# A layer of differential attention and gated recurrence: head 0's gates per channel block, one weight unit for both gates of a head

**Trace summary.** The page is one execution under the profiler, slowest core; times in us unless marked ns, Lnnn a source line. Parts: engine busy times, 40 slices in busy tenths (PEclk is TensorE's granted clock), DMA queues, the critical chain, the costliest instruction groups (busy, mean ns, idle before and its releaser), DMA issues.

```text
span 526.7 us, 8818 instructions; the slowest of 8 cores (520.1 to 526.7 us)
## 1 busy us (share of the span) xinstructions
PE 478.5 (91%) x3224; PEld 428.2 (81%) x3224; DVE 335.1 (64%) x488; ACT 239.9 (46%) x334; POOL 93.3 (18%) x84
## 2 busy tenths in 40 slices
PE   0797489799999999999999999998999999989777
PEld 0775369688989888989999999996888888879767
DVE  1477997577776799778485757475654212486864
ACT  2576834734425453364073544265332202557651
POOL 0200420000000000000459772324000000034230
PEclk9998689989999999999999999999999999989898
DMA  7999328845544645457505050500225052877950
GB/s 219 308 273 272 102 70 246 234 126 182 153 137 129 193 121 160 125 183 215 160 2 161 1 161 1 161 0 2 67 94 161 18 162 81 247 230 206 266 169 21
DMA packets 80697, 76.60 MB, mean 145 GB/s; under 512 B 1360, under 2 KB 79632, under 8 KB 80656
## 3 DMA queue, kind: packets, MB, share of 16 engines
q1 hardware_dynamic: 80656, 76.05, 48.3%
HBM read 75.79 MB, written 0.26 MB: 144 GB/s over the span
## 4 chain that ended last, share of the span: by engine, by line
PE 69%; DVE 10%; DMA 6%; issue 5%; ACT 4%; SPq 3%; POOL 1%; DVEq 0%; ACTq 0%; POOLq 0%
PE PS L434 14%; PE PS L435 14%; PE PS L436 14%; PE PS L447 5%; PE PS L448 5%; DMA wraw_more<-w_mod 5%; DVE wsplit L1086 3%; SPq L414 3%; PE PS L515 3%; PE PS L499 2%; ACT wsplit L808 2%; PE PS L716 2%; PE PS L579 2%; PE PS L531 2%; PE PS L578 2%
## 5 line engine op out<-in xcount | busy, mean ns | idle before, releaser
L1086 DVE TENSOR_TENSOR wsplit<-wraw,wsplit 128x2048 fp32r<-128x2048 f32 (+1 forms) x57 | 114.9, 2024 | 43.8 <-ACT wsplit L808 42.8
L808 ACT ACTIVATE wsplit<-wraw 128x2048 fp32r<-128x2048 f32 (+1 forms) x58 | 97.3, 1679 | 16.4 <-DMA wraw<-w_in 9.6
L434 PE MATMUL PS<-hT,wsplit 128*128 128x512 f32 (+1 forms) x192 | 71.3, 372 | 6.8 <-DVE wsplit L1086 6.5
L435 PE MATMUL PS<-hT,wsplit 128*128 128x512 f32 (+1 forms) x192 | 69.7, 363 | 0.0
L436 PE MATMUL PS<-hT,wsplit 128*128 128x512 f32 (+1 forms) x192 | 69.5, 362 | 0.0
L434 PE MATMUL PS<-wsplit,hT 128*128 128x256 f32 x192 | 55.3, 288 | 0.0
L436 PE MATMUL PS<-wsplit,hT 128*128 128x256 f32 x192 | 54.3, 283 | 0.0
L435 PE MATMUL PS<-wsplit,hT 128*128 128x256 f32 x192 | 54.3, 283 | 0.0
L447 PE MATMUL PS<-wsplit,hown 128*128 128x256 f32 x192 | 47.2, 285 | 3.2 <-DVE wsplit L1086 3.2
L434 PEld LDWEIGHTS PS<-hT,wsplit 128*128 128x128 f32 x192 | 37.3, 194 | 13.3 <-issue 8.2
L448 PE MATMUL PS<-wsplit,hown 128*128 128x256 f32 x192 | 46.1, 280 | 0.0
(11 more groups left out here) (253 smaller groups left out, 1045.0 us busy)
## 6 DMA issues: line engine op xcount, KB each, us to landing
wraw<-w_in SPq DMA_DIRECT2D x35, 1024.0 KB, 6.5
wraw<-w_mod SPq DMA_DIRECT2D x10, 1024.0 KB, 10.0
wraw<-w_f SPq DMA_DIRECT2D x8, 512.0 KB, 4.3
wraw<-w_b SPq DMA_DIRECT2D x8, 512.0 KB, 4.2
xt<-tokens SPq DMA_DIRECT2D x3, 1024.0 KB, 12.3
wraw<-w_br_hgrn SPq DMA_DIRECT2D x3, 1024.0 KB, 7.4
wraw<-w_br_attn SPq DMA_DIRECT2D x3, 1024.0 KB, 6.4
wraw<-w_out SPq DMA_DIRECT2D x3, 1024.0 KB, 7.4
```

What stands on the lines that cost most here:

```text
L434: mm(dst, xh, yh, start=first, stop=False)
L435: mm(dst, xh, yl, start=False, stop=False)
L808: f(split_buffer(m)[:, 0, :, 0:w], wraw[RAW[n]][:, :, 0:w], ACT.Copy).then_inc(hi_ready, 1)
L1086: v.tensor_tensor(s[:, 1, :, 0:w], wraw[RAW[n]][:, :, 0:w], s[:, 0, :, 0:w].bitcast(F32), ALU.subtract).then_inc(lo_dve, 1)
```

**Timings so far.**

| | before |
|---|---|
| time, median of 3 runs | 524.6 us (524.22 to 524.68) |
| the profiled execution's own time | 528.24 us |
| its span, slowest core (of 520.1 to 526.7) | 526.7 us |
| TensorE busy in the span | 478.5 us (91%) |
| VectorE, ScalarE, GpSimd busy | 335.1, 239.9, 93.3 us |
| loads of 40 slices of 13.2 us each, the first four | 219, 308, 273, 272 GB/s |
| granted TensorE clock in tenths, the first eight slices | 9, 9, 9, 8, 6, 8, 9, 9 |
| a split's upper part, ScalarE, mean | 1679 ns |
| a split's lower part, VectorE, mean | 2024 ns |

**Reference program.**

```python
def _rms(u, gain):
    uf = u.astype(jnp.float32)
    y = uf * lax.rsqrt(jnp.mean(uf * uf, axis=-1, keepdims=True) + EPS)
    return (y * gain.astype(jnp.float32)).astype(u.dtype)
...
def _log_forget(a, lb):
    B, T, _ = a.shape
    f = lb + (1.0 - lb) * jax.nn.sigmoid(a.astype(jnp.float32))
    return jnp.log(f).reshape(B, T, H_HEADS, H_DK)
...
def reference(x, c, ctx, c_ctx, w_mod, b_mod, norm_gain, w_in, q_norm_gain, k_norm_gain,
...
        mod = jax.nn.silu(c) @ w_mod[l] + b_mod[l]
        shift, scale, gate = jnp.split(mod[:, None, :], 3, axis=-1)
        mod_c = jax.nn.silu(c_ctx) @ w_mod[l] + b_mod[l]
        shift_c, scale_c, gate_c = jnp.split(mod_c, 3, axis=-1)
        h = _rms(x, norm_gain[l]) * (1.0 + scale) + shift
        hc = _rms(ctx, norm_gain[l]) * (1.0 + scale_c) + shift_c
...
        q_h = jax.nn.silu(h @ _cols(W, "hgrn_q")).reshape(B, T, H_HEADS, H_DK)
        f_l = _log_forget(h @ _cols(W, "hgrn_f_fwd"), lb_f)
        b_l = _log_forget(h @ _cols(W, "hgrn_f_bwd"), lb_b)
...
        f_c = _log_forget(hc @ _cols(W, "hgrn_f_fwd"), lb_f)
        b_c = _log_forget(hc @ _cols(W, "hgrn_f_bwd"), lb_b)
...
        o_h, o_hc = _hgrn2_bidir(q_h, f_l, b_l, v_hl, q_hc, f_c, b_c, v_hc)
        y = _merge(h, W, o_a, o_h, lam_init, subln_gain[l], hgrn_norm_gain[l],
                   w_br_attn[l], w_br_hgrn[l], w_out[l])
...
        x = x + gate * y
    return x
```

**Patch.** The weights of the gates f and b of a head are laid side by side by the host (w_fb) and come as one unit of 256 columns. Head 0's unit is loaded between the fourth and the fifth modulation unit, and its gates run one channel block at a time between the modulation products, as the block's tokens become ready. The tokens' loads alternate with the first modulation loads, and the tables that are needed later are loaded behind the last modulation unit. VectorE makes both halves of all token blocks, and GpSimd only copies the core's own tokens out of them. The split of a unit and the decays of a head are now steps of the list, so their place is written out: the decays of a head run one head later, the scores two heads later. Four own products instead of seven run ahead of head 2, and eight instead of five among the key blocks. Split buffers: one for even heads' gates, one for odd heads' (and the key units), and one for the own products, apart from the first.

```diff
@@ -49,12 +49,13 @@
 
 SMALL = {}
 _at = 0
-for _n, _w in (("cc", 2 * KB), ("bm", 3 * KB), ("ng", KB), ("lb", 4 * HEADS), ("gH", 1), ("gA", 1), ("gq", 1),
-               ("gk", DH), ("ident", P), ("sel", TOK), ("cosl", 4 * DH), ("sinl", 4 * DH),
-               ("coso", TOK), ("sino", TOK), ("parts", 2), ("pairs", P), ("rot", P), ("mf", NEAR), ("mb", NEAR)):
+for _n, _w in (("cc", 2 * KB), ("bm", 3 * KB), ("ng", KB), ("lb", 4 * HEADS), ("parts", 2), ("ident", P),
+               ("gH", 1), ("gA", 1), ("gq", 1), ("gk", DH), ("sel", TOK), ("cosl", 4 * DH), ("sinl", 4 * DH),
+               ("coso", TOK), ("sino", TOK), ("pairs", P), ("rot", P), ("mf", NEAR), ("mb", NEAR)):
     SMALL[_n] = slice(_at, _at + _w)
     _at += _w
 SMALL_COLS = _at
+SMALL_FIRST = SMALL["gH"].start
 
 
 
@@ -71,75 +72,125 @@
 
 def first_steps():
 
-    steps, waiting, own = [], [], iter(units_of("hq", "q", "zH", "zA", "gA", "gH"))
+    steps, own = [], iter(units_of("hq", "q", "zH", "zA", "gA", "gH"))
+    split, waiting = iter(units_of("hq", "q", "zH", "zA", "gA", "gH")), []
 
     def step(*what):
         steps.append(what)
+
+    def flush():
         while waiting:
-            steps.append(("join",) + waiting.pop())
+            step("join", *waiting.pop())
 
     def product():
+        flush()
         what = next(own)
         step("own", *what)
         waiting.append(what)
 
-    for h in range(HEADS):
+    def split_next():
+        what = next(split, None)
+        if what is not None:
+            step("split", *what)
+
+    step("split", "fb", 1)
+    split_next()
+    step("f", 0)
+    step("b", 0)
+    step("decays_f", 0)
+    split_next()
+    step("f", 1)
+    step("b", 1)
+    step("decays_f", 1)
+    split_next()
+    product()
+    split_next()
+    product()
+    step("split", "fb", 2)
+    product()
+    product()
+    flush()
+    step("decays_b", 0)
+    split_next()
+    step("split", "fb", 3)
+    for h in range(2, HEADS):
         step("f", h)
+        flush()
+        step("scan", h - 2)
+        if h == 2:
+            step("decays_b", 1)
+        else:
+            step("decays_f", h - 1)
+            step("decays_b", h - 1)
         product()
-        if h < 2:
-            product()
+        split_next()
         step("b", h)
+        flush()
         product()
-        if h == 0:
-            product()
-        if h > 0:
-            step("scan", h - 1)
+        split_next()
+        step("split", *(("fb", h + 2) if h + 2 < HEADS else ("k", h + 2 - HEADS)))
         if h == 4:
             step("qss")
         if h == 5:
             step("qrot")
+    step("scan", HEADS - 2)
+    step("decays_f", HEADS - 1)
+    step("decays_b", HEADS - 1)
     for i in range(KBLOCKS):
         step("k", i)
+        flush()
         if i == 1:
             step("scan", HEADS - 1)
-        if i % 3 == 2:
+        if i % 3:
             product()
+            split_next()
+        if i % 3 == 2 and i < 6:
+            step("split", "k", i // 3 + 2)
         if i >= 2:
-            steps.append(("kT", i - 2))
+            step("kT", i - 2)
         if 2 <= i < 2 + LEVELS + 1:
             step("intra", i - 2)
-    product()
-    steps.append(("join",) + waiting.pop())
+    flush()
     return steps
 
 
 STEPS = first_steps()
 
-UNITS = list(MOD)
-for _s in STEPS:
-    if _s[0] in ("f", "b"):
-        UNITS.append(_s)
-    elif _s[0] == "own":
-        UNITS.append(_s[1:])
-    elif _s[0] == "k" and _s[1] % 3 == 0:
-        UNITS.append(("k", _s[1] // 3))
+UNITS = MOD[:4] + [("fb", 0)] + MOD[4:]
+UNITS += [_s[1:] for _s in STEPS if _s[0] == "split"]
 UNITS += units_of("gv", "i")
 UNITS += TAIL
 
 PLAIN = [n for n, (m, u) in enumerate(UNITS) if m == "i"]
-SPLIT = [n for n, (m, u) in enumerate(UNITS) if m in ("f", "b", "k") or (m, u) in OWN]
+SPLIT = [n for n, (m, u) in enumerate(UNITS) if m in ("fb", "k") or (m, u) in OWN]
 FIRST_TAIL = SPLIT.index(UNITS.index(TAIL[0]))
+BEGIN = len(MOD) + 1
 
 
 RAW = []
 for _n, _unit in enumerate(UNITS):
     _t = _n - (len(UNITS) - len(TAIL))
-    if _unit in MOD:
-        RAW.append((0, 1, 2, RING)[_n % 4])
+    if _n < BEGIN:
+        RAW.append((0, 1, 2, RING, 0, 1, 2, RING, 0)[_n])
     elif _t >= 0 and _t % 4 == 3:
         RAW.append(RING if _t == 3 else RING + 1)
     else:
         RAW.append((_n - len(MOD) - max(_t, 0) // 4) % RING)
+
+
+def slot_of(what, u):
+
+    if what == "mod":
+        return MOD.index((what, u)) % 2
+    if what in ("fb", "k"):
+        return 0 if u % 2 else 2
+    if what == "hq":
+        return (1, 2, 0, 1)[u]
+    return 1
+
+
+SLOT = [slot_of(*UNITS[n]) for n in SPLIT[:FIRST_TAIL]]
+SLOT_BEFORE = [max((p for p in range(m) if SLOT[p] == SLOT[m]), default=None) for m in range(FIRST_TAIL)]
 BEFORE = [max((m for m in range(n) if RAW[m] == RAW[n]), default=None) for n in range(len(UNITS))]
 
 
...
@@ -339,8 +390,8 @@
 
         def unit_source(n):
             what, u = UNITS[n]
-            if what in ("f", "b"):
-                m, c0, w = a["w_" + what], u * P, P
+            if what == "fb":
+                m, c0, w = a["w_fb"], u * UC, UC
             elif what == "mod":
                 m, c0, w = a["w_mod"], u * UC, UC
             elif what == "gv":
...
@@ -391,13 +442,16 @@
 
         @block.sync
         def _(sp):
-            sp.dma_start(small[:], a["small"]).then_inc(small_in, 16)
-
-            for i in range(TILES // 2):
+            sp.dma_start(small[:, 0:SMALL_FIRST], a["small"][:, 0:SMALL_FIRST]).then_inc(small_in, 16)
+
+            def tokens_load(i):
                 sp.dma_start(xt[:, 2 * i:2 * i + 2, :],
                              a["tokens"][2 * i * P:(2 * i + 2) * P, :].rearrange("(t p) d -> p t d", p=P)
                              ).then_inc(x_in[i], 16)
+
             for n in range(len(UNITS)):
+                if n < TILES // 2:
+                    tokens_load(n)
                 before = BEFORE[n]
                 if before is not None:
 
@@ -412,7 +466,8 @@
                     sp.wait_ge(sum_ready, KB if RAW[n] == RING else 2 * KB)
                 src, w = unit_source(n)
                 sp.dma_start(wraw[RAW[n]][:, :, 0:w], src).then_inc(raw_in[RAW[n]], 16)
-                if UNITS[n] == ("f", 0):
+                if UNITS[n] == MOD[-1]:
+                    sp.dma_start(small[:, SMALL_FIRST:], a["small"][:, SMALL_FIRST:]).then_inc(tables_in, 16)
                     sp.dma_start(masks[:], a["masks"]).then_inc(masks_in, 16)
                     sp.dma_start(lamq[:], a["lam"].rearrange("p (i d) -> p i d", d=DH)).then_inc(lam_in, 16)
                 if UNITS[n] == ("v", 0):
...
@@ -467,11 +524,11 @@
                 o = OWN.index(("mod", u))
                 pair = o // 2
                 pe.wait_ge(prod_copied, o + 1)
-                if pair >= 2:
-                    pe.wait_ge(mod_final, pair - 1)
+                if pair > 0:
+                    pe.wait_ge(mod_final, pair)
                 for cb in range(2):
-                    j = 2 * (2 * (o % 2) + cb)
-                    last = mm(ps[2 if pair % 2 else 7][:, j:j + 2], prod[0:4, o % 2, cb * P:(cb + 1) * P],
+                    j = 8 * pair + 2 * (2 * (o % 2) + cb)
+                    last = mm(ps[7][:, j:j + 2], prod[0:4, o % 2, cb * P:(cb + 1) * P],
                               c["parts"][0:4, :], start=True, stop=True)
                 last.then_inc(joined, 1)
 
...
@@ -532,35 +590,47 @@
                                   split_buffer(m)[:, :, k, cb * P:(cb + 1) * P], start=(k == 0), stop=(k == KB - 1))
                 last.then_inc(prod_ready, 1)
 
+            def gate_f_block(h, k):
+
+                def toks(part):
+                    return hT[:, k, part, :].rearrange("p (a b) -> p a b", b=TC)[:, 0::2, :]
+                w = split_buffer(split_index("fb", h))
+                return mm3(ps[0].rearrange("p (a b) -> p a b", b=TC), w[:, 0, k, 0:P], w[:, 1, k, 0:P],
+                           toks(0), toks(1), k == 0, k == KB - 1)
+
+            def gate_b_block(h, k, bank, t):
+                w = split_buffer(split_index("fb", h))
+                return mm3(PS[:, bank, 0:t.stop - t.start], w[:, 0, k, P:UC], w[:, 1, k, P:UC],
+                           hT[:, k, 0, t], hT[:, k, 1, t], k == 0, k == KB - 1)
+
             def gate_f_logits(h):
 
-                m = split_index("f", h)
-                lo_wait(pe, m)
-                if h > 0:
-                    pe.wait_ge(f_copied, h)
-
-                def toks(k, part):
-                    return hT[:, k, part, :].rearrange("p (a b) -> p a b", b=TC)[:, 0::2, :]
-                w = split_buffer(m)
+                lo_wait(pe, split_index("fb", h))
+                pe.wait_ge(f_copied, h)
                 for k in range(KB):
-                    if h == 0:
-                        h_wait(pe, k)
-                    last = mm3(ps[0].rearrange("p (a b) -> p a b", b=TC), w[:, 0, k, 0:P], w[:, 1, k, 0:P],
-                               toks(k, 0), toks(k, 1), k == 0, k == KB - 1)
```

(261 more changed lines are left out.)

12 lines of the change are left out of this document (3 added, 9 removed).

**After the run.** Slower: a run takes 6.0% more time than it did.

| | before | after |
|---|---|---|
| time, median | 524.41 us (524.11 to 524.68) | 556.84 us (555.8 to 584.58) |
| ratio, 95% interval | | 1.0601 (1.0575 to 1.0626) |
| profiled execution: its own time, span of the slowest core | 528.24, 526.7 us | 555.8, 554.3 us |
| TensorE busy | 478.5 us | 501.8 us |
| VectorE busy | 335.1 us | 328.3 us |

What follows compares the result with a forecast made beforehand. Where the change acts, loads bind first, then a relay between ScalarE, VectorE and TensorE; from head 2 on, TensorE. Saving 13.6 - 1.5 - 1.5, about 10.6 us, gave 514.0 us, range 508.0 to 520.5.

Steps and rivals of the forecast that it cites:

- ring of waits through VectorE: From head 2 on: both own splits share one buffer around the decays, 20.6 us against a 20.82 us period; 1.5 us charged.
- the time to be won at the start: Before head 2: 8.80 us for head 0's backward gates, 3.1 us idle, 1.7 us at clock 0.83; 13.6 us saved.
- The loads and the first gates: Start: last load lands about 1 us later; head 1's gates start near 74 us with head 0's backward gates done.
- 1.5 us given back: First heads: single buffers for own weights and the later splits cost about 1.5 us of the saving.
- The outcome that I had named for a loss: Ring takes 23 us in six heads (13 us lost), start saves only 8: about 530 us; chance of slower 0.06.
- The rest of the work only moves: Work outside the start and the ring from head 2 on: only moves, with no time charged.

**Why the prediction was wrong.**

The forecast was 514 us, faster by about 10.6 us; the change made the kernel 32.4 us slower (556.8 against 524.4). The main cause in the program, shown by an experiment, is a ring of waits through VectorE: the weights of a head's second own product are split only behind the decays of the head before, and the own products have one buffer. The forecast charged 1.5 us for this ring; in heads 5 to 7 it cost 9.7 us (52.45 us where the kernel before took 42.78). With nothing changed but the place of the decays, these heads took 42.44 us and the kernel went from 3.2% to 1.3% above the kernel before, some 10 of the 17 us that the program costs. The second step that failed is the time to be won at the start: 13.6 us were forecast and 1.7 us came on the best core. Spreading four own products that stood in a row there took off another 4 to 5 us, and left 0.4%. The other 15 us or so of the 32.4 go with a clock of 0.81 for about 160 us on most cores of the chip of that comparison; its cause is open.

Point by point, in the order of the forecast (core 7 of the kernel after is read where nothing else is said, as its clock never fell to 0.81, against core 0 of the kernel before):

- **The loads and the first gates: right.** The forecast was that head 1's gates start near 74 us with both gates of head 0 behind them. On core 7 they started at 74.75 us, on the eight cores at 73.3 to 77.8; before, only head 0's forward gate was done at that time.

- **What was to be saved behind that: 13.6 us forecast, almost nothing found.** The sum was 8.8 us for head 0's backward gates, 3.1 us of idle and 1.7 us of low clock, less 1.5 us given back; the step that failed is that idle and low clock would go. From the start of head 1's gates (before: from 74.59 us) to the copy of head 2's backward gate, TensorE's idle doubled from 3.3 to 6.7 us, and its work took 3.5 us longer than the same work before (47.33 us, against 59.50 less 8.80 for the gates and 6.9 for three own products). That is the clock: before, it was near half once in this stretch (0.53 from 107.59 to 110.59 us), after, three times (0.56 from 74.75, 0.50 from 95.75, 0.55 from 116.75 us, each for 3 us), each time behind idle. The whole stretch, before and after (stretch, length, busy times of the engines with TensorE first, clock):

```profile
74.59:137.37 62.78, 59.50 (x373) 53.38 (x373) 46.15 (x71) 27.90 (x37) 0.00 (x0) 0.97 0.62 185
```

```profile
74.75:128.81 54.06, 47.33 (x265) 41.90 (x265) 34.23 (x47) 20.24 (x27) 0.00 (x0) 0.91 0.55 167
```

Head 1's two gates took 15.2 us, at a granted clock of 0.89. Then four own products stood in a row and took 16.6 us (90.2 to 106.8), where each is 2.3 us with its join, 9.3 in all. Their weights were split in time. What TensorE waited for, 4.8 us in all, was ScalarE's copy of each product, because the join (small matrix products that read the copy) now stands ahead of the next product; before, it stood behind it. For the copy of the first it waited 2.8 us, as ScalarE first copied head 1's gate and made the upper part of a split, and the product after that wait ran at half clock. Head 0's scores then waited 1.9 us for its decays. These are all the waits of TensorE from 40 to 130 us on that core (waited for, us in total, times, longest):

```profile
PE PS L557 <- ACT prod L912: 4.8, 4, 2.8
PE PS L489 <- DVE wsplit L1183: 4.5, 2, 2.5
PE PS L489 <- DVE hT L1221: 3.6, 2, 2.4
PE PS L648 <- DVE qdec L1325: 1.9, 1, 1.9
PE PS L518 <- DVE wsplit L1183: 1.3, 1, 1.3
```

They sum to 16.1 us. The same view of the kernel before:

```profile
PE PS L434 <- DVE wsplit L1086: 6.5, 1, 6.5
PE PS L447 <- DVE wsplit L1086: 3.2, 2, 1.7
PE PS L461 <- DVE wsplit L1086: 3.1, 2, 1.7
PE PS L499 <- ACT prod L825: 1.6, 1, 1.6
PE PS L474 <- ACT prod L825: 1.0, 2, 0.7
```

That is 15.4 us, and 0.2 more for GpSimd. The idle was moved, not removed. On core 7 this left a gain of 1.7 us at head 2's backward gate (8.6 us earlier, less 6.9 us for three own products still to be made), on the slowest core of a run of the same kernel on another chip, where head 1's gates started 3.4 us later (78.15 us), a loss of 3.4. With two of the four products back between the gates of head 1, and the buffers dealt out to suit, the way from head 1's forward gate to head 2's backward gate was 4.9 us shorter (44.15 us against 49.04), 2.2 us of it idle and 2.7 us clock, and the kernel 4 to 5 us faster.

- **The VectorE ring: seen, but summed for the wrong head.** I had the ring (copy, upper part, two lower parts, decays, lower part, product) at 20.6 us for a plain head, a tie with TensorE's 20.82 us, and charged 1.5 us. For plain heads nothing speaks against that: the period after is 20.78 us, without idle. But in heads 4 to 6 VectorE has more to do: the norm of q (a reciprocal of 3.35 us and a product of 0.75), the rotation of q, and the end of a SiLU, for which it must first wait 2.77 us for ScalarE. In a ring that is nearly tied, most of that lands on TensorE: in head 5, 4.66 us of extra work (179.35 to 184.01 us) became 3.79 us of idle. In heads 5 to 7 TensorE stood idle for 7.1 us, and 2.7 us more are its low clock behind the first of the two gaps. The timeline of VectorE from head 4's end to head 6's second own split, and of TensorE behind it, shows it on core 7 (start, length, operation, and in brackets the idle before it):

```profile
174.94 4.49 DVE L1183 TENSOR_TENSOR wsplit<-wraw,wsplit 128x2048 fp32r<-128x2048 f32 x2 [5.23 <-ACT wsplit L900]
179.35 3.35 DVE L1401 RECIPROCAL qroot<-qroot 128x512 f32<-128x512 f32 x1
182.80 0.75 DVE L1402 SCALAR_TENSOR_TENSOR qu<-qr,vecs,qroot 128x512 f32<-128x512 f32 x1
...
184.78 0.41 DVE L1294 SCALAR_TENSOR_TENSOR kf<-kf,om,small 128x192 f32<-128x192 f32 x1
...
193.27 0.28 DVE L1325 TENSOR_TENSOR qdec<-qcum,hq 128x128 f32<-128x128 f32 x1
193.47 2.28 DVE L1183 TENSOR_TENSOR wsplit<-wraw,wsplit 128x2048 fp32r<-128x2048 f32 x1
...
196.01 0.55 PE L504 MATMUL PS<-wsplit,hown 128*128 128x256 f32 x1 [3.79 <-DVE wsplit L1183]
...
211.62 0.69 DVE L1338 TENSOR_TENSOR zH_out<-silu_in,zH_out 128x512 f32<-128x512 f32 x1 [2.77 <-ACTq L1011]
...
221.10 2.28 DVE L1183 TENSOR_TENSOR wsplit<-wraw,wsplit 128x2048 fp32r<-128x2048 f32 x1
...
223.64 0.36 PE L504 MATMUL PS<-wsplit,hown 128*128 128x256 f32 x1 [3.31 <-DVE wsplit L1183]
```

TensorE's product starts behind the last split, after 3.79 us of idle in head 5 and 3.31 us in head 6. Ahead of all this VectorE itself stood still for 5.23 us, waiting for an upper part that could not be made sooner, because the one own buffer was still in use: that is how an engine busy 14.65 of 20.78 us could hold the others up. A second own buffer was not tried. From the backward gate of head 2 to that of head 7 the kernel after lost 9.3 us on core 7 (115.68 against 106.38), all of it from head 5 on; with the decays behind the split, heads 5 to 7 took 42.44 us with no idle, against 52.45 to 52.99. The outcome that I had named for a loss (this ring at 23 us in all six heads and only 8 us saved at the start) named the ring, though it was too long in two heads only, and had too small a chance, 6%.

- **"The rest of the work only moves": not quite.** The way from the last head to the first key block took 1.8 to 2.8 us longer, since the scores of head 6 waited 1.7 to 1.8 us for their decays. The key blocks took longer by no more than the four own products that now stand among them on one core, and by 1.5 us more on another. With both edits (the decays moved, the four products spread) 0.4% remain. On the cores compared that is 3.2 us: 3.8 on the way to the first key block and 2.0 behind the last one, less 1.9 saved in the start and 0.7 in the heads. What would take these off was not tried.

- **The clock.** Nothing in the forecast allowed for it. On the chip of the comparison six cores of the profiled execution went to 0.81 for about 162 us each, cores 0 and 1 from about 127 to 289 us, cores 2 to 5 from about 206 to 368 us, each soon after TensorE had come back from idle and a half clock. Cores 6 and 7 came back from the same idle near 200 us and did not fall; their spans were 12 to 15 us shorter than core 4's. Holding TensorE up for 13.9 us in the kernel before, on another chip, did not bring it on, and four executions of the kernel after on a third chip had no core under 0.95. Nor does a low clock need this program: on those two chips two or four cores had a mean clock of 0.81 to 0.93 in 3 of 20 executions of the kernel before, and in 6 of 10 of the kernel with both of the edits told above (all on the third chip), which then took 541 to 556 us. The Trainium skill, "TensorE: Matmul & The Clock Gate", Part 1, describes a limit on current that takes a whole die of four cores to 13/16 (81%) of its clock. The level fits the 0.81 of these rows; but here two cores of the second die stayed out, and the kernel before had all eight cores at 1.00 from 130 to 480 us, with TensorE busy for 344 of these 350 us. What sets it off is left open: no experiment here separated it from the chip.

**What to carry to other kernels.**

When a change gives a stage one buffer where it had a rotation, write down the ring of waits through that buffer, and sum it for the fullest pass of the loop, not for the plain one: a ring that ties with the bound engine passes extra operations on to it, here 3.79 us of 4.66. Put the long work of the helper engine behind the short step that feeds the bound engine, and look at the last pass too, where a result may be wanted sooner. Short products that each wait for a copy by another engine belong between long stages that hide it; four in a row took 16.6 us where their matrix work was 9.3.

**What the runs showed of the hardware.**

- A lower part of 128x768 elements on VectorE took 2.58 us before, where GpSimd had started a like operation 0.11 us ahead of it (54.73 us, 1.86 us long), and 0.96 us after, where GpSimd was idle when it started. The Trainium skill, "SBUF — State Buffer", section "SBUF: two separate sides", says that the two engines share a pair of ports which one of them holds for a whole instruction, and VectorE needs it when both its inputs lie in SBUF; these rows agree. So does the one of four such parts before during which GpSimd ran nothing: 0.95 us. The two engines together had been slower than VectorE alone: 2.58 us for two blocks against twice 0.96. From the timelines of VectorE, the kernels before (core 0) and after (core 7):

```profile
54.84 2.58 DVE L1134 TENSOR_TENSOR hT<-htmp,hT 128x768 fp32r<-128x768 f32 x1
...
61.77 0.95 DVE L1134 TENSOR_TENSOR hT<-htmp,hT 128x768 fp32r<-128x768 f32 x1
```

```profile
61.00 0.96 DVE L1221 TENSOR_TENSOR hT<-htmp,hT 128x768 fp32r<-128x768 f32 x1
```

- A third level of TensorE's clock, 0.81, held for about 162 us on each of six cores, which fell and rose in pairs of neighbours; on core 4 TensorE was busy 156.96 of 160.00 us in it.
